# A fused attention, Fourier and SwiGLU layer on eight cores: another order for the opening, the late modulation columns and the folds

**Trace summary.** How to read it: one execution, slowest core, us unless ns; L and a number is a source line. 1 busy time by engine, 2 the same in 40 slices (tenths; PEclk the granted TensorE clock), 3 DMA queues, 4 the chain that set the end, 5 groups by cost and what they waited for, 6 DMA issues and landing times.

```text
span 1411.3 us, 28188 instructions; the slowest of 8 cores (1402.2 to 1411.3 us)
## 1 busy us (share of the span) xinstructions
PE 1303.4 (92%) x10768; PEld 648.0 (46%) x10768; DVE 516.4 (37%) x867; ACT 788.2 (56%) x980; POOL 155.3 (11%) x227
## 2 busy tenths in 40 slices
PE   2278989999999999999999997999999999999997
PEld 2246444444444444444444443554444444444443
DVE  3366354555234433322111232763112211124443
ACT  4057767888999989999999831672111111111111
POOL 1124111111011201100000000220000000000000
PEclk9989999999999999999999998999999999999999
DMA  9950343311412112322342378672416312023231
GB/s 238 192 115 19 57 85 61 83 39 35 80 28 53 18 38 54 54 46 45 70 80 54 63 137 190 166 233 65 90 31 119 75 30 53 8 75 120 105 120 60
DMA packets 24180, 115.86 MB, mean 82 GB/s; under 512 B 3569, under 2 KB 3698, under 8 KB 20082
## 3 DMA queue, kind: packets, MB, share of 16 engines
q0 software_dynamic: 9072, 65.54, 26.0%
q1 hardware_dynamic: 14978, 48.52, 10.2%
HBM read 162.81 MB, written 16.78 MB: 127 GB/s over the span
## 4 chain that ended last, share of the span: by engine, by line
PE 78%; DMA 8%; DVE 5%; ACT 4%; issue 3%; SPq 1%; POOL 0%; DVEq 0%; ACTq 0%; POOLq 0%
PE PS L437 44%; PE PS L523 11%; PE PS L779 11%; PE PS L539 10%; DMA SB<-w_ada 3%; DVE SB L967 3%; ACT SB L918 3%; DMA x_scratch<-SB 2%; DMA SB<-w_mix 1%; DMA SB<-x 1%; PE PS L537 1%; PE PS L642 1%; PE PS L506 0%; DVE SB L978 0%; ACT SB L824 0%
## 5 line engine op out<-in xcount | busy, mean ns | idle before, releaser
L437 PE MATMUL PS<-SB 128*128 128x512 bf16 (+1 forms) x3328 | 749.4, 374 | 19.6 <-DMA SB<-w_mix 8.6
L918 ACT ACTIVATE SB<-PS 128x1024 bf16<-128x1024 f32 x576 | 562.7, 1024 | 82.2 <-PE PS L523 74.8
L437 PEld LDWEIGHTS PS<-SB 128*128 128x128 bf16 x3328 | 304.3, 99 | 381.2 <-issue 90.9
L967 DVE TENSOR_TENSOR SB<-PS,SB 128x512 f32<-128x512 f32 (+3 forms) x294 | 194.4, 676 | 417.4 <-PE PS L437 253.4
L523 PE MATMUL PS<-SB 64*128 64x512 bf16 x1152 | 225.4, 390 | 8.1 <-ACT SB L918 5.4
L539 PE MATMUL PS<-SB 128*128 128x65 bf16 x4608 | 190.1, 194 | 0.0
L957 ACT ACTIVATE SB<-PS 128x512 f32<-128x512 f32 x88 | 52.4, 597 | 241.2 <-PE PS L437 240.1
L539 PEld LDWEIGHTS PS<-SB 128*128 128x128 bf16 x4608 | 162.1, 98 | 52.4 <-issue 50.9
L967 DVE TENSOR_TENSOR SB<-SB 128x512 f32<-128x512 f32 (+3 forms) x210 | 143.4, 694 | 41.3 <-POOL SB L1324 19.5
L779 PE MATMUL PS<-SB 128*128 128x512 bf16 x704 | 152.1, 379 | 1.0 <-DVE SB L967 1.0
L975 DVE SCALAR_TENSOR_TENSOR SB<-SB,PS 128x512 f32<-128x512 f32 x64 | 44.0, 688 | 213.7 <-PE PS L437 213.7
(11 more groups left out here) (67 smaller groups left out, 370.5 us busy)
## 6 DMA issues: line engine op xcount, KB each, us to landing
SB<-w_mix POOLq DMA_DIRECT2D x32, 896.0 KB, 7.7
SB<-x SPq DMA_DIRECT2D x32, 512.0 KB, 10.6
SB<-w_ada POOLq DMA_DIRECT2D x12, 1024.0 KB, 9.6
SB<-w_gu POOLq DMA_DIRECT2D x11, 1024.0 KB, 8.5
x_scratch<-SB SPq DMA_DIRECT2D x16, 512.0 KB, 6.6
SB<-x_scratch SPq DMA_DIRECT2D x16, 512.0 KB, 3.6
out<-SB SPq DMA_DIRECT2D x16, 512.0 KB, 2.7
SB<-w_dn POOLq DMA_DIRECT2D x2, 2048.0 KB, 19.3
```

What stands on the lines that cost most here:

```text
L437: ins = h.matmul(out, lhsT=lhs(k), rhs=rhs(k), start=k == 0, stop=k == n - 1 and not more)
L918: h.activation(out=PT(n), in_=bank((n % 2) * 2, 2), func=AF.Exp, scale=1.0).then_inc(s["exp"], 1)
L967: return h.tensor_tensor(out=out, in0=a, in1=b, op=op)
```

**Starting point.**

- time, median of 3 runs: 1412.41 us (1412.08 to 1413.42)
- profiled execution: its own time: 1413.29 us
- profiled execution: span of the slowest core (core 5): 1411.3 us
- spans of the eight cores: 1402.2 to 1411.3 us
- mean granted TensorE clock of the cores: 0.983 to 0.987
- TensorE busy: 1303.4 us (92%)
- ScalarE busy: 788.2 us (56%)
- VectorE busy: 516.4 us (37%)
- GpSimd busy: 155.3 us (11%)
- chain that ended last, TensorE's share: 78%

**Reference program.**

```python
sh_m, sc_m, gt_m, sh_f, sc_f, gt_f = jnp.split(silu(c) @ w_ada + b_ada, 6)
h_c = rms_norm(ctx, g_norm_mix) * (1 + csc_m) + csh_m
kc, vc = split(h_c @ w_in[:, Q_W:V_END])            # 256 context keys
h_x = rms_norm(x, g_norm_mix) * (1 + sc_m) + sh_m
qx, kx, vx, fx, glx = split_in_proj(h_x @ w_in)     # 16 query heads, 4 kv heads, width 64
qx, kx = apply_rope(rms_norm(qx, g_q)), apply_rope(rms_norm(kx, g_k))
attn = softmax(qx @ [kc, kx].T / 8) @ [vc, vx]      # 2048 queries, 2304 keys
four = real(fft2(fx, axes=(positions, channels)))   # 4 groups of 128 channels
g_attn, g_four = split(sigmoid(glx + b_gate))
x = x + gt_m * ((g_attn * (attn @ w_attn_proj) + g_four * (four @ w_fourier_proj)) @ w_o)
x = x + gt_f * swiglu(rms_norm(x, g_norm_ffn) * (1 + sc_f) + sh_f, w_gate_up, w_down)
return rms_norm(x, g_final)
```

**Patch.** In `tensor()`, query groups 0 and 1 are turned in front of the third key pair; before, all four were turned behind it. In `scalar()`, the squares of the joining x tiles (`norms_x`) stand one step earlier each, and the turned groups 0 and 1 are read out earlier. In `plan()`, the second late column moves from directly behind the first group's last Fourier projection into the next group, every later piece of modulation work moves one place on, and the last stands between query projections 12 and 13; the query projections beside the mixing get another spacing. The folds start at slot END + 2 or later, at a place from 2 to 6 inside a unit of nine slots, and the channel transforms follow them.

```diff
         if fg == 0:
-            longs += [("q", 4), f[0], ("q", 5), f[1], f[2], late.pop(0), f[3], late.pop(0)]
+            longs += [("q", 4), f[0], ("q", 5), f[1], f[2], late.pop(0), f[3]]
         else:
             longs += [("q", 4 + 2 * fg), f[0], late.pop(0), ("q", 5 + 2 * fg), f[1], f[2], late.pop(0), f[3]]
-    longs += [("q", 12), ("q", 13)]
+    longs += [("q", 12), late.pop(0), ("q", 13)]
...
-        for _ in range((2 if L % 2 == 0 else 1) if nq < 28 else 1):
+        for _ in range((2 if L % 3 == 0 or L == 1 else 1) if nq < 28 else 1):
...
                     fg = cur[1] // 4
-                    shorts += [(b + 6 + a, "ch", fg * 4 + a) for a in range(4)]
-                    shorts += [(b + 10, "gx", fg), (b + 12, "px", fg)]
+                    at = b + 2
+                    while not 2 <= at % UB <= UB - 3:
+                        at += 1
+                    end["fold", fg] = at
+                    shorts += [(at + 4 + a, "ch", fg * 4 + a) for a in range(4)]
+                    shorts += [(at + 8, "gx", fg), (at + 10, "px", fg)]
...
                 q_mm(2 * i, 2 * i, 0, 1)
                 q_mm(2 * i + 1, 2 * i + 1, 0, 1)
+            if i == 1:
+                turn_q(0, 0)
+                turn_q(1, 1)
         turn_k(0)
-        for i in range(4):
-            turn_q(i, i)
+        turn_q(2, 2)
+        turn_q(3, 3)
...
         rstd_q(0)
         square_k(1)
         values(1)
+        norms_x(NFIRST // 2)
         rstd_k(1)
+        square_q(2, 2, hsq_f[0])
         rstd_q(1)
-        square_q(2, 2, hsq_f[0])
         square_q(3, 3, hsq_f[1])
+        turned_q(0, 0)
         rstd_q(2)
-        norms_x(NFIRST // 2)
+        turned_q(1, 1)
         square_k(2)
         values(2)
+        norms_x(NFIRST // 2 + 1)
         rstd_q(3)
         rstd_k(2)
         turned_k(0)
-        for i in range(4):
-            turned_q(i, i)
-        norms_x(NFIRST // 2 + 1)
+        turned_q(2, 2)
+        norms_x(NKP - 1)
+        turned_q(3, 3)
...
-            if b == 0:
-                norms_x(NKP - 1)
...
-        folds = {END["f", 4 * fg + 3] + 2 + piece: (fg, piece) for fg in range(4) for piece in range(3)}
+        folds = {END["fold", fg] + piece: (fg, piece) for fg in range(4) for piece in range(3)}
```

**Outcome.** Faster: a run takes 0.68% less time than it did.

The changed kernel takes 1403.78 us (median; 1402.15 to 1404.52) against 1412.25 us for the kernel before in the same comparison: 8.5 us less by the medians, whose quotient is 0.9940; the recorded ratio is 0.9932, 95% interval [0.9916, 0.9948]. Medians and ratios here are over undisturbed executions.

A forecast was written before the change was run, and what follows sets the result against it. TensorE was taken to bound the kernel where the change acts, losing time only at stops and in the half clock behind them. 1412.4 - 7.3 (late column) - 5.0 (fold) + 1.5 (opening) = 1401.6 us, range 1396.5 to 1407.5.

The forecast's parts named there:

- The late column: Attention stage, second late modulation column: TensorE's 4.80 us weight wait and about 2.5 us of half-clock work go, 7.3 us together.
- The fold: VectorE's fold before a unit's read-out: TensorE's 2.7 us wait and about 2.3 us of low clock go, 5.0 us together.
- The clock term of 2.3 us: Behind the wait for the fold: about 2.3 us of low clock would go, by the late column's pattern.
- The opening: From third key pair to first exponentials: new turning and squares lose 0 to 2 us net, 1.5 us in the sum.
- the 0 to 3.5 us: Opening, first score matmul: put at 97.5 to 101 us, where before it started at 97.50 us.
- the 2 us behind them: Behind the first scores: 1.5 to 2 us come back since no squares stand between the first exponentials.
- strongest way to the other side: Low clock moves with stops, folds hold TensorE: some 13 us back, 1413 us; chances 0.08 within 0.2%, 0.05 slower.

**Why the prediction was right, and where its terms were off.**

The forecast was 1401.6 us (1396.5 to 1407.5); the changed kernel took 1403.78 us against 1412.25 us. The main cause of the gain is the order of the late modulation pieces. The second late column no longer follows the first by one projection, so TensorE no longer stands at a weight load that has not landed. Put alone into the kernel before, this order gave a ratio of 0.9937, where the whole change has 0.9932; with it alone taken back, the kernel took 1410.9 us, where the kernel before took 1414.3 us in the same comparison.

- **The late column: 7.3 us forecast (4.80 us of wait, 2.5 us of half clock), held for the core it was read from.** Core 5's third unit fell from 28.2 to 21.2 us, the median core's from 26.3 to 21.2 us (waits there 3.1 to 5.3 us by core). The fourth unit grew by 0.6 us. The forecast left out a second gain from the new order of pieces: the ninth and tenth units together fell from 49.2 to 47.5 us in every kernel with that order and in none without it. A third stop goes with it: early in the ninth unit TensorE waited 1.6 us for VectorE on all eight cores of the kernel before, and in no kernel with the new order. Core 5 before, TensorE:

```profile
315.09 1.02 PE L437 MATMUL PS<-SB 128*128 128x512 bf16 x4 [1.61 <-DVE SB L967]
```

The last Fourier projections end two slots earlier with the new order, and the channel transforms of the last group move ahead with them; which of these frees the wait was not tried.
- **The half clock is a cost of the stop.** The granted clock halved (2.4 to 1.2 GHz) as TensorE took up work behind the wait, for 3.4 to 6.8 us on all eight cores; with the wait gone no core shows it there, and with the order taken back all eight do. By the Trainium skill, "TensorE: Matmul & The Clock Gate", section "HAM oscillation — how this bites in real kernels", a wait for DMA long enough makes the array start its next tile at half rate; the traces agree, with 1.89 us for four 128x512 matmuls behind the stop and 1.04 us later.
- **The fold: 5.0 us forecast, 2.3 to 2.7 us measured in the two units that it touches, 3.0 to 4.1 us from the first query square to the end.** The mechanism was right: VectorE's fold piece stood before the read-out of the values that TensorE waited for, 2.7 us. Two sizes were off. The clock term of 2.3 us was taken from core 5 and put on all; before, only four of eight cores had half clock there. And the fold costs time where it now stands: the sixth unit grew from 21.7 to 23.0 us. With the folds alone put back the kernel took 1408.2 us (the kernel before 1414.3 us in the same comparison), with the fifth unit 3.8 us longer and the sixth 1.1 us shorter than in the changed kernel.
- **The opening: a loss of 1.5 us forecast, a gain of about 1.5 us measured.** This step failed in its sign. The first scores came later, as forecast (24.9 to 25.7 us after the first query square, at the low end of the 0 to 3.5 us), and the 2 us behind them came back as forecast (first exponential 0.8 us sooner after the scores, the next twelve 1.2 us faster). I had summed the later scores at their worst. What the forecast did not have is that the old opening runs one of two courses: with the squares of the joining x tiles at their old places, 13 of 32 cores in four traces took 74.3 to 74.8 us from the first query square to the second unit and 19 took 77.0 to 77.7 us, with a longer half clock at its end; with the squares at their new places all 32 cores of four traces took 73.5 to 75.7 us. The mean fell by 1.6 us. With only the early turning put back, the stretch took 0.7 us less than in the changed kernel (one trace). So the squares carry the gain, and the early turning moves TensorE's wait from behind the third key pair to in front of it.
- **A cost that the forecast put at nothing.** The late query projections' new spacing was not priced. The 11th to 22nd unit took 251.7 us in all kernels with the old spacing and 252.4 us in all with the new one: 0.7 us lost.
- **The sum landed near partly by luck.** The terms' errors ran against each other: the fold was put 1 to 2.7 us too high, the opening about 3 us too low, and the ninth and tenth units' 1.7 us were left out. So the median core gained 12.1 us from its first query square on, more than the 10.8 us forecast, and yet the median time only 8.5 us. The forecast read its terms on core 5, the slowest before, and took the slowest core's gain for their sum. In the two traces the median core's whole span fell by 11.3 us and the slowest core's by 9.6 us, from core 5, which started early and stood longest, to core 0, which started last (first query square at 78.2 us against 72.6 us for core 5 before). But this is only in part an effect of the change. Over 19 other executions of the kernel before, the slowest core lay 4.7 us above the median core on average, against 5.5 us in the four of the changed kernel: about 1 us. The rest of the gap between 12.1 and 8.5 us lies in which executions are compared: the kernel before had a median of 1412.25 us here and of 1413.7 and 1414.3 us in later comparisons. The starts vary by themselves: nothing ahead of the first query square is changed, and the last starts of the eight traces range from 75.4 to 78.9 us.

The forecast's strongest way to the other side, that the low clock and the waits would move instead of leave, did not come about in the units. In the opening it did: on core 5 TensorE waited 10.4 us there after the change and 9.8 us with the old opening put back.

**What to carry to other kernels.**

Where several loads share one buffer, count the work between one use and the next and hold it against the measured time from issue to landing (here 9.6 us at the median, and the old spacing of 11.4 us held only 6.6 us of work, the other 4.8 us being the wait); the Trainium skill, "Trainium Kernel Development and Optimization", section "Best Practices", advises a double buffer for such overlap. Here spacing the uses removed the wait without a second buffer, which was not tried. Look for a side engine's piece that stands before a read-out on which the main engine depends, and move it to where nothing waits behind it, but charge it at its new place too. When the time is the slowest core's, read each term on all cores and over several executions: a stretch can run one of two courses, and a median over the cores then jumps between them, and which core is the slowest changes from one execution to the next.

**What the runs showed of the hardware.**

The half clock does not go by the length of the stop in front of it. The stop of 2.7 us before the fifth unit brought 3.4 us of half clock on three cores, 6.8 us on one and none on four; the shorter stop of 1.7 us at the same place, with the folds put back or with the late order alone, brought 3.4 us on 15 of 16 cores. Core 3 of the kernel before has the long stop at full clock:

```profile
226.87 0.27 PE L537 MATMUL PS<-SB 128*128 128x260 bf16 x1 [2.70 <-DVE SB L967]
```

where core 5 took 0.37 us for the same matmul behind the same wait. And in the opening one half-clock stretch of 13.7 us on every core became, on six of eight cores, one of 3.4 us and one of 10.2 us when the idle time was split, the same 13.6 us in all; on the two others it was a single stretch of 6.8 us, and these two have two more stretches of 3.4 us before the first unit ends or just at its end, where the six have one.
